# S5 stage of a bidirectional hybrid layer: the scan chain held in PSUM, ScalarE's copies reordered, and the gate tiles spread over the scan blocks

## What was changed

Three things. The scan's input (`gd`) and the real half of the product behind it (`p_re`) lie in PSUM, and the scan writes over its input; the room comes from the turned weights, which now pass through one PSUM bank in two halves instead of through two banks. ScalarE copies the next block's weights, in two halves, ahead of the swap of the slot sums or behind the swap of the edges, and the swap behind the scan moves behind the copy of the output rows. Of the sixteen gate tiles four are multiplied ahead of the loop, before the first block weights are waited for, and one in each of blocks 0 to 11, through one PSUM region; their splits and loads move with them. Four modulation tiles instead of six stand ahead of the loop, one in each block up to 11, and then up to three.

```diff
@@ -1639,11 +1639,11 @@
 ADA1, ADA2 = 2 * KT, N_MOD - KT
 N_ADA = ADA2 - ADA1
 
-ADA_FIRST = 6
+ADA_FIRST, FIRST_GATES = 4, 4
 PAD = 32 - NCW
 GATES = 2 * KT
 T_RING = 5
-ada_block = lambda b: ADA_FIRST + (N_ADA - ADA_FIRST) * b // (N_BLOCKS - 1)
+ada_block = lambda b: ADA_FIRST + min(b + 2 * max(b - GATES + FIRST_GATES, 0), N_ADA - ADA_FIRST)
 
 
 def phase_s5(K):
@@ -1667,9 +1667,8 @@
         ph = f("h_products", [P, DG, 2, SLOTS + 1])
         edge, edge_swapped = f("edge", [P, DG, 2]), f("edge_swapped", [P, DG])
         gt, gsw = f("g_tmp", [P, DG, NCW]), f("g_swapped", [P, DG, NCW])
-        gd, gs = f("g_in", [P, DG, POS5]), f("g_scan", [P, DG, POS5])
         decay = f("scan_decay", [P, DG, POS5])
-        pq, psw = f("pq", [P, 2, DG, NCW]), f("p_swapped", [P, DG, NCW])
+        p_im, psw = f("p_im", [P, DG, NCW]), f("p_swapped", [P, DG, NCW])
         h_padded, y_rows = f("h_block", [P, DG * NCW + PAD]), f("y_rows", [P, P])
         h = h_padded[:, 0:DG * NCW].rearrange("p (n c) -> p n c", c=NCW)
         fin, h0 = f("s5_first", [P, 2, G_S5]), f("h0", [P, 2, G_S5])
@@ -1677,7 +1676,9 @@
         ada_raw = f("ada_raw_2", [P, ADA_RAW, KT, P])
         bank = K.ps("s5_banks", [P, 8, 512], st)
         x = bank[:, 0:GB, 0:2 * X5].rearrange("p g (d c) -> p d g c", d=2)
-        turned = bank[:, 5:7, :].rearrange("p b (g c) -> p (b g) c", c=P)
+        turned = bank[:, 5, :].rearrange("p (g c) -> p g c", c=P)
+        gd = bank[:, 6, 0:DG * POS5].rearrange("p (n c) -> p n c", c=POS5)
+        p_re = bank[:, 6, 256:256 + DG * NCW].rearrange("p (n c) -> p n c", c=NCW)
         y_rows_ps = bank[:, 7, 0:P]
         y_ps = bank[:, 7, P:2 * P].rearrange("p (n c) -> p n c", c=32)[:, :, 0:NCW]
         rows_ps = bank[:, 4, 0:KS * P_S5]
@@ -1685,7 +1686,7 @@
         s_t = [K.sem(f"s5_t_{i}") for i in range(T_RING)]
         s_yt, s_ytc = K.sem("s5_y_rows"), K.sem("s5_y_rows_copied")
         s_h0, s_gate = K.sem("s5_h0_in"), K.sem("gate_read")
-        gate_ps = lambda j: bank[:, j % GB, 0:W]
+        gate_ps = bank[:, 7, 512 - W:512]
         q0 = K.place["ga", 0]
         s_bc, s_m, s_yo = [K.sem(f"s5_bc_{i}") for i in range(2)], [K.sem(f"s5_m_in_{i}") for i in range(M_RING)], [K.sem(f"s5_y_out_{i}") for i in range(2)]
         s_u = [K.sem(f"s5_u_{i}") for i in range(U_RING)]
@@ -1762,24 +1763,20 @@
                 sync.dma_start(strip_eye[:, :], K.i["strip_eye"]).then_inc(s_d, 16)
                 load_table(0)
                 load_weights(0)
-                for q in range(K.next_load, q0 + 4 + RAW):
-                    load_tile(K, sync, q)
+                load_inputs(0)
                 load_table(1)
                 load_weights(1)
+                for _ in range(FIRST_GATES):
+                    load_tile(K, sync, K.next_load)
+                    K.next_load += 1
+                sync.dma_start(h0[:, :, :], K.i["s5_h0"]).then_inc(s_h0, 16)
                 for n in range(2):
                     ada_load(K, sync, n, ada_raw)
-                load_inputs(0)
-                sync.dma_start(h0[:, :, :], K.i["s5_h0"]).then_inc(s_h0, 16)
-                for q in range(max(K.next_load, q0 + 4 + RAW), q0 + 9 + RAW):
-                    load_tile(K, sync, q)
                 load_table(2)
                 load_inputs(1)
                 load_weights(2)
                 for n in range(2, 4):
                     ada_load(K, sync, n, ada_raw)
-                for q in range(q0 + 9 + RAW, q0 + GATES + RAW):
-                    load_tile(K, sync, q)
-                K.next_load = q0 + GATES + RAW
                 load_table(3)
                 load_inputs(2)
                 for n in range(4, ADA_FIRST + ADA_RAW):
@@ -1791,6 +1788,9 @@
                     if b + 4 < NB:
                         load_weights(b + 4)
                         load_table(b + 4)
+                    if b and FIRST_GATES + b < GATES:
+                        load_tile(K, sync, K.next_load)
+                        K.next_load += 1
                     if b + 3 < NB:
                         load_inputs(b + 3)
                     for n in range(ada_block(b) + ADA_RAW, min(ada_block(b + 1) + ADA_RAW, N_ADA) if b + 1 < NB else 0):
@@ -1860,13 +1860,13 @@
 
             @block.tensor
             def _(pe):
-                def turn_weights(b):
+                def turn_weights(b, half):
 
                     pe.wait_ge(s_wre, b + 1)
-                    if b:
-                        pe.wait_ge(s_w, b)
-                    for n in range(DG):
-                        mm = pe.transpose(turned[:, n, :], flat(wt[0][:, n, :, :]), K.ident[:, :])
+                    if b or half:
+                        pe.wait_ge(s_w, 2 * b + half)
+                    for n in range(GB):
+                        mm = pe.transpose(turned[:, n, :], flat(wt[0][:, half * GB + n, :, :]), K.ident[:, :])
                     mm.then_inc(s_turned, 1)
 
                 def kernel_rows(b):
@@ -1888,7 +1888,7 @@
 
                     pe.wait_ge(s_u[b % U_RING], 16 * (b // U_RING + 1))
                     pe.wait_ge(s_first, b + 1)
-                    pe.wait_ge(s_w, b + 1)
+                    pe.wait_ge(s_w, 2 * b + 2)
                     if b:
                         pe.wait_ge(s_gt, b)
                     for n in range(DG):
@@ -1921,52 +1921,53 @@
                     pe.wait_ge(s_ytc, b + 1)
                     pe.transpose(bank[:, 7, P:2 * P], y_rows[:, :], K.ident[:, :]).then_inc(s_y, 1)
 
-                def gates(first, end):
-                    for j in range(first, end):
-                        if j >= GB:
-                            pe.wait_ge(s_gate, j - GB + 1)
-                        multiply(K, pe, q0 + j, gate_ps(j), lambda a, k: K.hn[:, a, k, WIN0 + HALO:WIN0 + HALO + W]).then_inc(K.tile_done, 1)
-
-                gates(0, 5)
+                def gate(j):
+
+                    multiply(K, pe, q0 + j, gate_ps, lambda a, k: K.hn[:, a, k, WIN0 + HALO:WIN0 + HALO + W]).then_inc(K.tile_done, 1)
+
+                for j in range(FIRST_GATES):
+                    if j:
+                        pe.wait_ge(s_gate, j)
+                    gate(j)
+                turn_weights(0, 0)
+                turn_weights(0, 1)
+                chunk_inputs(0)
                 modulation(0, 1)
-                turn_weights(0)
-                gates(5, 8)
-                modulation(1, 2)
-                gates(8, 10)
+                turn_weights(1, 0)
                 kernel_rows(0)
-                turn_weights(1)
-                gates(10, 13)
-                modulation(2, 4)
-                gates(13, GATES)
-                pe.wait_ge(s_gate, GATES)
-                chunk_inputs(0)
-                modulation(4, ADA_FIRST)
+                turn_weights(1, 1)
+                modulation(1, ADA_FIRST)
                 for b in range(NB):
                     if b + 1 < NB:
                         chunk_inputs(b + 1)
+                    pe.wait_ge(s_gate, min(FIRST_GATES + b, GATES))
                     if b >= 2:
                         turn_outputs(b - 2)
                     if b + 1 < NB:
                         kernel_rows(b + 1)
                     if b + 2 < NB:
-                        turn_weights(b + 2)
+                        turn_weights(b + 2, 0)
                     if b:
                         outputs(b - 1)
-                        if b + 1 < NB:
-                            pe.wait_ge(s_ytc, b)
+                    if b + 2 < NB:
+                        turn_weights(b + 2, 1)
+                    if b:
+                        pe.wait_ge(s_ytc, b)
                     if b + 1 < NB:
                         modulation(ada_block(b), ada_block(b + 1))
+                    if FIRST_GATES + b < GATES:
+                        gate(FIRST_GATES + b)
                 turn_outputs(NB - 2)
                 outputs(NB - 1)
                 turn_outputs(NB - 1)
 
             @block.scalar
             def _(act):
-                def weights(b):
-                    act.wait_ge(s_turned, b + 1)
+                def weights(b, half):
+                    act.wait_ge(s_turned, 2 * b + half + 1)
                     if b >= 2:
                         act.wait_ge(s_x, b - 1)
-                    act.activation(w1[:, b % 2, :, :], turned, ACT.Copy).then_inc(s_w, 1)
+                    act.activation(w1[:, b % 2, half * GB:half * GB + GB, :], turned, ACT.Copy).then_inc(s_w, 1)
 
                 def rows(b):
                     act.wait_ge(s_k, b + 1)
@@ -2003,21 +2004,21 @@
                     act.activation(ub[:, :, 0], ub[:, :, NU5], ACT.Copy, scale=last)
                     act.activation(ub[:, :, U5 - 1], ub[:, :, NCW], ACT.Copy, scale=last).then_inc(s_first, 1)
 
-                def gates(first, end):
-                    for j in range(first, end):
-                        act.wait_ge(K.tile_done, q0 + j + 1)
-                        split_high(K, act, q0 + j + PAIRS)
```

(54 more changed lines are left out.)

## What the kernel has to compute

```python
def s5_direction(u, h0_re, h0_im, a_re, a_im, log_dt, b_re, b_im, c_re, c_im, reverse):
    lam = lax.complex(a_re, a_im)
    dt = jnp.exp(log_dt)[:, None]
    a_bar = jnp.exp(lam * dt)
    b_bar = ((a_bar - 1.0) / lam)[..., None] * lax.complex(b_re, b_im)
    bu = lax.complex(jnp.einsum('blgp,gnp->blgn', u, jnp.real(b_bar)),
                     jnp.einsum('blgp,gnp->blgn', u, jnp.imag(b_bar)))
    pos = n_tok - 1 if reverse else 0
    bu = bu.at[:, pos].add(a_bar * lax.complex(h0_re, h0_im))
    _, hs = lax.associative_scan(_scan_combine, (a_seq, bu), reverse=reverse, axis=1)
    y = (jnp.einsum('blgn,gpn->blgp', jnp.real(hs), c_re)
         - jnp.einsum('blgn,gpn->blgp', jnp.imag(hs), c_im))
    h_fin = hs[:, pos]
    return y, jnp.real(h_fin), jnp.imag(h_fin)
...
    y_b = y_s @ w_br_b[l]
    merged = jax.nn.sigmoid(gate_a) * y_a + jax.nn.sigmoid(gate_b) * y_b
```

## Baseline

| | |
|---|---|
| time, median of 3 | 1393.24 us (1393.17 to 1404.37) |
| profiled execution, its own time | 1402.92 us |
| its span, core 1, the slowest | 1401.4 us |
| spans of the cores | 1378.7 to 1401.4 us |
| mean granted TensorE clock | 0.844 to 0.853 |
| busy: TensorE, VectorE, ScalarE, GpSimd | 76%, 63%, 42%, 30% |
| S5 phase in the trace | about 836 to 1143 us |

### Its profile

One profiled execution on the slowest core, in us unless ns is written; L12 is line 12 of the kernel. 1 busy time (PEld: TensorE's weight loads), 2 busy tenths in 40 slices (PEclk: granted clock), 3 DMA queues, 4 the chain that ended last, 5 costly groups with the idle time before them and its releaser, 6 DMA issues. The chain is left out here.

```text
span 1401.4 us, 32096 instructions; the slowest of 8 cores (1378.7 to 1401.4 us)
## 1 busy us (share of the span) xinstructions
PE 1063.7 (76%) x11338; PEld 866.4 (62%) x11338; DVE 878.3 (63%) x1996; ACT 585.0 (42%) x1274; POOL 423.5 (30%) x531
## 2 busy tenths in 40 slices
PE   3603988887787788787999867866767667789997
PEld 1202676566556566566656647856656556679996
DVE  5884767566675657465523314669898836657764
ACT  3252354433724364433623313423343327466654
POOL 1593234032141414033142314356666410000000
PEclk9755999789989999789999978757767768889999
DMA  8704130001110020002042236745555436848874
GB/s 255 249 7 159 33 99 17 18 16 53 39 33 17 31 61 17 17 16 70 27 99 52 53 92 175 220 119 142 151 157 143 119 49 215 305 145 251 263 234 150
DMA packets 91117, 152.92 MB, mean 109 GB/s; under 512 B 24400, under 2 KB 60640, under 8 KB 90832
## 3 DMA queue, kind: packets, MB, share of 16 engines
q1 hardware_dynamic: 73408, 144.20, 34.3%
q10 hardware_dynamic: 16896, 5.24, 1.8%
q0 software_dynamic: 656, 1.42, 0.6%
HBM read 136.91 MB, written 13.93 MB: 108 GB/s over the span
## 5 line engine op out<-in xcount | busy, mean ns | idle before, releaser
L284 PE MATMUL bank<-hn,w_pair 128*128 128x396 bf16 (+5 forms) x2112 | 369.8, 326 | 13.2 <-DVE k_ch L1471 6.4
L284 PEld LDWEIGHTS bank<-hn,w_pair 128*128 128x128 bf16 x2112 | 208.4, 103 | 123.5 <-issue 37.6
L260 ACT ACTIVATE w_pair<-w_raw 128x1024 bf16<-128x1024 f32 x156 | 163.2, 1048 | 144.3 <-PE bank L284 27.5
L269 DVE TENSOR_TENSOR w_pair<-w_raw,w_pair 128x1024 bf16<-128x1024 f32 (+1 forms) x113 | 139.9, 1238 | 118.5 <-ACT w_pair L260 117.0
L269 POOL TENSOR_TENSOR w_pair<-w_raw,w_pair 128x1024 bf16<-128x1024 f32 x43 | 91.5, 2129 | 327.1 <-ACT w_pair L260 326.4
L284 PE MATMUL tail_bank<-hn,w_pair 128*128 128x192 bf16 x1056 | 91.4, 250 | 5.0 <-DVE hn L2365 4.0
L284 PEld LDWEIGHTS tail_bank<-hn,w_pair 128*128 128x128 bf16 x1056 | 88.9, 99 | 7.7 <-issue 7.3
L1896 PE MATMUL s_banks<-u_block,w 128*128 128x137 f32 x256 | 60.4, 425 | 41.6 <-ACT w L1969 39.6
L1471 DVE SCALAR_TENSOR_TENSOR k_ch<-bank,conv_w_t,k_ch 128x128 f32<-128x128 f32 (+1 forms) x256 | 76.5, 354 | 18.7 <-ACT k_ch L1302 12.6
L1471 DVE SCALAR_TENSOR_TENSOR v_ch<-bank,conv_w_t,v_ch 128x128 f32<-128x128 f32 (+1 forms) x256 | 76.9, 353 | 13.1 <-ACT v_ch L1302 6.0
L1406 ACT ACTIVATE u<-bank 128x128 f32<-128x128 f32 x88 | 21.9, 279 | 150.1 <-PE bank L1239 149.4
(11 more groups left out here) (390 smaller groups left out, 2179.9 us busy)
## 6 DMA issues: line engine op xcount, KB each, us to landing
w_raw<-in_w_gu SPq DMA_DIRECT2D x44, 512.0 KB, 4.8
w_raw<-in_w_qkvz SPq DMA_DIRECT2D x32, 512.0 KB, 4.5
ada_raw<-in_w_ada SPq DMA_DIRECT2D x24, 512.0 KB, 5.6
ada_raw<-in_w_ada_rows SPq DMA_DIRECT2D x16, 512.0 KB, 5.6
w_raw<-in_w_down SPq DMA_DIRECT2D x16, 512.0 KB, 4.9
u_block<-scratch_u SPq DMA_DIRECT2D x16, 320.0 KB, 5.1
x_t<-in_x SPq DMA_DIRECT2D x8, 560.0 KB, 16.2
scratch_u<-k_ch ACTq DMA_DIRECT2D x16, 272.0 KB, 3.8
```

What stands on the lines that cost most here:

```text
L260: act.activation(K.w_pair[:, q % PAIRS, 0, 0:kt, :], K.w_raw[:, q % RAW, 0:kt, :], ACT.Copy).then_inc(K.w_high, 1)
L269: eng.tensor_tensor(K.w_pair[:, q % PAIRS, 1, 0:kt, :], K.w_raw[:, q % RAW, 0:kt, :], K.w_pair[:, q % PAIRS, 0, 0:kt, :], ALU.subtract).th ...
L284: mm = pe.matmul(out, K.w_pair[:, q % PAIRS, w, k, :], x(a, k), start=begin and i == 0, stop=end and i == n - 1)
```

## Forecast, written ahead of the run

The prediction took VectorE to set the pace in the S5 loop. Start -38, loop -8 and behind the loop -4 summed to -50 us, 1343, taken as 1345 in case one was delayed; range 1323 to 1369.

## Timing with the edit

Faster: a run takes 1.5% less time than it did.

| | |
|---|---|
| time after, median | 1374.9 us |
| time before, same chip, median | 1393.2 us |
| ratio after / before | 0.985, 95% interval 0.981 to 0.989 |
| profiled execution after, its own time | 1374.84 us, span 1373.3 us (core 5, the slowest) |
| spans of the cores after | 1352.5 to 1373.3 us |

The kernel is 1.5% faster, 18 us. The forecast was 50 us, 1345, with 1369 as its upper end. In one of the four executions after the change one die ran slower; such executions are left out from here on, which makes the median after 1374.8 us.

The account below looks back on a forecast made before the run.

Parts of the forecast that it names:

- 8 us less: S5 loop, 16 blocks: VectorE nets about -12 us, TensorE near its limit takes some 4 us back, so -8 us.
- The loop starts 38 us earlier: Ahead of the loop: with four gate tiles instead of sixteen, block 0 starts at about 863 us instead of 901.67.
- Startup waits in the first two blocks stay as they were: Start of the loop: the first two blocks still wait for block weights and modulation tiles, as before the change.
- PSUM operands take about 1 us a block off VectorE: Loop: GpSimd no longer holds up the scan, products and two adds; they lose about 1.0 us a block, 16 in all.
- Twelve lower halves: Loop: twelve lower halves come to VectorE at 1.46 us each in the mean, adding 17 us.
- The waits for the turned output, 12.9 us, mostly go: Loop: VectorE's 12.9 us of waits for the turned output should mostly go, since ScalarE copies the weights earlier.
- TensorE comes close to its limit, 4 us, with about 3 us a gate tile: Loop: a gate tile adds about 3 us a block to TensorE's 10.2 us, which takes some 4 us back.
- The outcome that was feared most: Loop: TensorE at low clock needs about 17 us a block, 16 blocks grow 2.6 us each: 1400 us; slower 0.04.
- Four us less waiting behind the loop: Behind the loop: two more weight tiles are already loaded, an estimated 4 us less waiting for them.

## Looking back

### Why the prediction was wrong

**The main cause.** The change started the S5 loop (16 blocks, VectorE the busiest engine) 34 us earlier, and the loop became 17 us longer, where 8 us less had been forecast: from the first to the last slot sum (the reduction that VectorE does once a block) it took 234.6 us instead of 217.8 in the mean of the cores. All of that stands in the first interval between two slot sums and in the last two, +7.4 and +12.3 us; the twelve between became 2.9 us shorter. At both ends the change puts three modulation products (each with a 512 KB tile) in a row. Their tiles come through a ring of two, so the load of the third cannot start before the first is used, and at one place it started another 4.3 us later because the queue of loads stood behind a small store. TensorE waited 5.25 us there, with the next block's inputs and the turned output (the block's result, transposed for VectorE to copy) behind it in program order, and VectorE stood still for 7.9 us, and for 8.6 one block later. With the same tiles spread evenly over the blocks the last two intervals went from 20.6 and 17.1 to 12.9 and 11.3 us. The kernel then took 1368.2 us against 1374.8 and 1375.1, and not 13 us less, as 5 us came back in the middle and 1 in the first interval.

**The step that failed.** The forecast reckoned the loop by one mean block times 16 and arrived at 8 us less. It put the last two blocks, in which the remaining modulation tiles stand three at a time, at nothing, and they cost 12.3 us; it took the first blocks to wait as before, and they cost 7.4 us.

Step by step:

- *The loop starts 38 us earlier.* Near: 34.4 us in the mean of the cores. Block 0 of the slowest core began at 866.6, not 863.
- *Startup waits in the first two blocks stay as they were.* Wrong by 7.4 us. Three modulation products stand ahead of the inputs of block 1. In the kernel with the even spread, two modulation tiles ahead of the loop instead of four took the first interval from 20.7 to 15.3 us, so they are most of it; it was 12.1 before the change, and the rest stays open. That did not make the kernel faster (1368.0 us against 1368.2): the tiles moved into the loop cost the same there.
- *PSUM operands take about 1 us a block off VectorE.* Right in direction and near in size. With the gate tiles left ahead of the loop, PSUM and the new order of copies took VectorE's busy time from 13.03 to 12.25 us a block. With them in the loop it is more: with the scan chain alone put back to SBUF VectorE was busy 15.33 us a block instead of 13.44, a block took 15.95 us instead of 14.07 and the kernel 1391.4 us. It is not a plain removal: the forecast put at nothing what GpSimd would hold instead. GpSimd's instructions have to run at some time, and VectorE's other instructions that read only SBUF are held instead. The scan fell from 944 to 579 ns while the table product rose from 744 to 1187. A pair of stretches shows both. Before, two products of GpSimd, 2.08 us, lie under the scan; after, four products lie under the table products. The kernel before, then the changed kernel:

```profile
1023.48 2.08 POOL L1718 TENSOR_TENSOR wt_im<-b_scaled,s_records 128x512 f32<-128x512 f32 x2 [0.24 <-issue]
...
1024.71 1.27 DVE L2138 TENSOR_TENSOR_SCAN g_scan<-scan_decay,g_in 128x200 f32<-128x200 f32 x1
```

```profile
1012.58 4.99 POOL L1845 TENSOR_TENSOR cc<-c_signed,s_records 128x576 f32<-128x576 f32 x4
...
1015.78 2.33 DVE L1719 TENSOR_TENSOR wt_re<-b_scaled,s_records 128x512 f32<-128x512 f32 x2
...
1022.32 0.58 DVE L2141 TENSOR_TENSOR_SCAN s_banks<-scan_decay,s_banks 128x200 f32<-128x200 f32 x1
```

  With those four products of GpSimd left out, four blocks in a row took 12.7 us instead of 13.8 in the mean, and the two table products of a block together 1.4 us instead of 2.1. The time of the kernel did not fall (1375.9 and 1380.3 us), where by its waits the queue of loads held the later blocks. The Trainium skill has a rule for this on its page "SBUF — State Buffer", section "Who interferes with whom": a VectorE instruction with two SBUF inputs contends with a GpSimd instruction that reads SBUF, for an exclusive lock, and one with at most one SBUF input, outside the two-port modes, does not. The trace agrees: the scan, with one operand in PSUM, stands at 0.58 us in every block, and the table products, both operands in SBUF, are held.
- *Twelve lower halves (VectorE's part in splitting a gate tile) cost 17 us.* Near: 1.23 us each in the middle, 14.8 us. An interval of the middle grew by 0.9 us (11.0 over twelve) when the gate tiles alone were moved.
- *The waits for the turned output, 12.9 us, mostly go.* Right in the middle, wrong in sum: from 905 to 1060 us 5.1 to 7.3 us of them, by core, became 0 to 0.3; after that 9.1 to 10.7 us became 19.5 to 22.0, most of it (16.5 us on the slowest core) in the two pieces behind a late modulation tile. On the slowest cores of the two traces the sum in the loop went from 12.9 to 16.5 us.
- *TensorE comes close to its limit, 4 us, with about 3 us a gate tile.* It did not in the middle with one product a block: from 904 to 1064 us VectorE was busy 152.4 of 160 us in the mean of the cores and TensorE 127.9, and on the slowest core TensorE waited 16 us for the copied output, in 9 blocks. I had taken TensorE's times at the clock of before. The granted clock of that stretch, in the mean of the cores, was 0.72 before, 0.75 with PSUM and the order of copies alone and 0.85 with the gate tiles in the loop as well, and on the slowest core a gate tile took 2.15 us in seven blocks and 3.5 to 4.0 in four. The outcome that was feared most, TensorE at a low clock with 17 us a block, did not come: a block of the middle took 14.07 us.
- *Four us less waiting behind the loop.* Right in direction: 7.8 us less from the last slot sum to the end, in the mean of the cores. Before, ScalarE waited 7.88 us for a weight tile early in the tail; after, TensorE runs through the first 144 products in 14.19 us without a break.

The sum: 4 us were missed at the start, 5 in the middle (2.9 won, 8 forecast) and 20 at the ends of the loop (7.4 and 12.3), and 4 more were won behind it, which leads from -50 to about -25, the difference of the two traces. The median times differ by 18 us. The 7 us between are the spread of the executions of before: its trace, of an execution of 1402.9 us, has a mean span of the cores of 1389.6 us, and two other executions of it, of 1392.8 and 1393.1 us, have 1382.4 and 1383.9. In which stretch of the program they differ is not shown.

### What to carry to other kernels

When work is spread over the blocks of a loop, look at the ends of the loop as well as at its mean block: a remainder put into the last blocks meets the depth of its ring and whatever its queue of loads waits for first, and one late load in an engine's program order holds all that stands behind it. Here that was 12.3 us in two blocks, and an even spread took 13.5 us out of them. An operand moved to PSUM freed an instruction from GpSimd, but the stall went in part to other instructions that read only SBUF: 1.5 of 2.8 us a block came back, so count the busy time of the engine and not the one instruction. Once one engine of a balanced loop is made faster, the next limit is close: with four of GpSimd's products left out it was a small store of 120 KB behind three large loads in the same queue, which landed up to 7.3 us later.

### What was not expected of the hardware

- The granted clock of TensorE was higher with the gate tiles in the loop: from 904 to 1064 us 0.85 in the mean of the cores, TensorE busy 127.9 of 160 us, against 0.72 before, busy 111.2. The busy time alone does not tell it: it was 121.6 us both with PSUM and the order of copies alone, at a clock of 0.75, and with the gate tiles in the loop and the scan chain in SBUF, at 0.83; and with the even spread two cores had 0.73 and 0.74 with TensorE busy 142 and 144 us. What sets it stays open.
- A copy of 8 columns is held as well: ahead of the slot sums it took 0.16 to 0.17 us where GpSimd stood still and up to 1.13 us beside its products, 0.69 in the mean of ten blocks of the changed kernel and 0.31 with four of those products left out.
- GpSimd is held in turn: its first product of a block took 0.40 us alone, and in one block 1.02 us, when it began while VectorE made a lower half of 1.22 us.
